# First stage of a hybrid attention block with a turn for every step, and tokens turned over by transposing DMAs

## The chip, the cores and the metric

The kernel runs on the eight cores of one Trainium2 chip. Each core takes one batch and one parity of query blocks: it normalises and projects all keys of its batch (33 blocks of 128 tokens, the first holding the meta tokens) and computes the outputs of 16 of them. No data pass between cores. The metric is the device time of the slowest core, as a median over runs.

## The reference

A decoder block with two attention branches on the same normalised input:

```
u = rmsnorm(h, g_pre);  cq, ckv, k_pe, z_mla, fq, fk, fv, f_logit, z_fox, gate_a, gate_b = split(u @ w_in)
q  = rmsnorm(cq) @ w_uq;  k_nope, v = rmsnorm(ckv) @ w_ukv        # 16 heads, latent ranks 256 and 128
MLA: softmax(causal([q_nope, rope(q_pe)] . [k_nope, rope(k_pe)])) @ v
FoX: softmax(causal(fq . fk + cum(t) - cum(s))) @ fv,  cum = cumsum(log_sigmoid(f_logit + b))
mixed = (sig(gate_a) * ((MLA * silu(z_mla)) @ W_a) + sig(gate_b) * ((FoX * silu(z_fox)) @ W_b)) @ w_out
out = h + rmsnorm(mixed, g_post)
```

## The kernel before

**Stages.** The first stage reads x block by block, normalises it, turns it over into uT (features on partitions, 8 x 128, by token), and forms the latents (432 columns: cq, ckv, k_pe, forget logits). The attention stage then runs 16 units (8 pairs of heads, MLA and FoX in turn), each a list of score groups: scores on TensorE, exp on ScalarE, values on TensorE, with projections of the coming units put between them by a planner that gives every group a budget of columns (`attention_plan`, line 135). Branch projections and the output stage follow.

**The first stage.** Each engine has a loop of its own over `TURNS` = 39 turns (`tensor_preamble` line 482, `scalar_preamble` 743, `vector_preamble` 861, `pool_preamble` 1123, `sync_preamble` 1288). The steps of one block, written out by hand, are:

- SyncE loads x into one of five buffers xs (line 1302), once the block five earlier is normalised and squared.
- ScalarE squares it and sums (line 751). GpSimd adds epsilon and raises to the power -1/2 (lines 1129 and 1131).
- VectorE multiplies by scale and gain into one of two buffers xn (line 872), in turn i for block i - 1.
- TensorE transposes the eight 128 x 128 squares into PSUM (line 527), in turn i for block i - 1; ScalarE copies them into uT (line 719), at the end of its turn.
- TensorE forms the latents (line 494), in turn i for block i - 2: 432 columns for a core's own (even) blocks, 176 for the others. ScalarE squares them (lines 769 and 770), in the same turn and ahead of the copy of uT; GpSimd scales (lines 1137 and 1139); VectorE writes the scaled latents and the rest (lines 910, 911, and a copy), for block i - 3; TensorE transposes them (line 505) and VectorE copies them out.
- Every four blocks GpSimd rotates k_pe (lines 1115 to 1121), TensorE transposes it (line 519), and SyncE stores it to memory (line 1315). It is read back for all key tiles after block 23 and after block 32 (line 1326).

Between them, from turn 14 on, stand the projections of the first MLA pair (`early`), one in each turn, into two more PSUM banks; keys and the first part of the queries are copied by ScalarE, the rest by VectorE. VectorE also computes the rotation's angles in the first turns, ScalarE their sine in turn 6; in turn 13 SyncE stores the transposed tables (line 1306), waits for them, and loads them to all rows (line 1311). GpSimd loads the pair's weights in turn 1 and waits for them (lines 1179 to 1187), and writes the column of ones of the values (line 1103, whole tile) in turn 3. The first score group (line 624) comes on TensorE behind all 39 turns.

What sets the order is each engine's own queue and the counts of semaphores that it waits for. SyncE's queue is one as well: its loop waits in front of each DMA, and what is behind it waits too.

## Time and profile before

| | us |
|---|---|
| median of 3 runs | 2026.08 |
| lowest, highest | 2025.7, 2231.64 |
| the profiled execution | 2027.68 |
| its span on the slowest core (5) | 2026.6 |
| spans of the other cores | 2020.1 to 2024.6 |

| engine | busy us | share |
|---|---|---|
| TensorE | 1867.0 | 92% |
| ScalarE | 1338.7 | 66% |
| VectorE | 921.4 | 45% |
| GpSimd | 463.5 | 23% |

The page cuts the span into 40 slices of 50.7 us. TensorE's busy tenths begin 2 6 6 6 9 9 9 and stay at 9 until near the end; the clock granted to it is 9 7 9 7 9 9 in tenths in the first slices. The mean clock of the slowest core is 0.979, of the others 0.982 to 0.986. The first stage fills the first three slices and a part of the fourth.

### The profile page before, as it was taken

The numbers are of one execution on the slowest core, as the hardware profiler recorded it, in microseconds if no ns is written. First come the engines' busy times: TensorE is split into PE (matmuls) and PEld (weight loads), VectorE is DVE, ScalarE is ACT, GpSimd is POOL, SyncE is SP. The second block draws the span as 40 slices with busy tenths as digits, with TensorE's granted clock in tenths as the row PEclk, the third lists the DMA queues.
The fourth block names the chain that finished last, engine by engine and source line by source line (L and its number), as shares of the span: only waits on it lengthen the run. The fifth ranks groups of instructions, "written<-read, shape, count | busy, mean of one in ns | idle before, by whom it ended". The sixth has DMA issues, their size and how long they took to land.

```text
span 2026.6 us, 34438 instructions; the slowest of 8 cores (2020.1 to 2026.6 us)
## 1 busy us (share of the span) xinstructions
PE 1867.0 (92%) x11239; PEld 949.9 (47%) x11239; DVE 921.4 (45%) x1523; ACT 1338.7 (66%) x1569; POOL 463.5 (23%) x735
## 2 busy tenths in 40 slices
PE   2666999999999999999999999999999998899998
PEld 1443544454445444544544454445445544444443
DVE  4575435543643364447344643554365332221127
ACT  3684677777777787778777777777777785511123
POOL 4574112111221122111111211211121111112432
PEclk9797999999999999999999999999999998999999
DMA  5542001100110010010001000110010022055318
GB/s 153 147 131 38 24 4 30 17 7 6 27 18 6 6 27 17 6 27 9 15 9 24 13 14 6 27 20 7 6 27 8 6 89 37 3 138 105 51 25 288
DMA packets 47085, 82.07 MB, mean 40 GB/s; under 512 B 10816, under 2 KB 24640, under 8 KB 46720
## 3 DMA queue, kind: packets, MB, share of 16 engines
q1 hardware_dynamic: 32016, 56.43, 8.9%
q0 software_dynamic: 14896, 23.43, 7.4%
q8 instruction: 96, 1.57, 0.3%
q14 instruction: 77, 0.63, 0.1%
HBM read 85.17 MB, written 18.11 MB: 51 GB/s over the span
## 4 chain that ended last, share of the span: by engine, by line
PE 77%; DVE 9%; issue 5%; ACT 4%; DMA 3%; POOL 2%; SPq 0%; DVEq 0%; ACTq 0%; POOLq 0%
PE ST L624 20%; PE OP L641 19%; PE PJ L578 6%; PE PJ L573 5%; PE PJ L553 5%; DVE REGM L832 3%; PE PJ L582 3%; PE OP L686 2%; PE ST L688 2%; PE PJ L688 2%; PE ST L686 2%; PE PJ L494 2%; ACT PTR L799 2%; DVE SM L969 1%; DVE SM L973 1%
## 5 line engine op out<-in xcount | busy, mean ns | idle before, releaser
L799 ACT ACTIVATE PTR<-ST 128x1024 bf16<-128x1024 f32 x1152 | 1149.4, 1024 | 401.3 <-PE ST L624 382.9
L832 DVE CAST REGF<-PJ 64x512 bf16<-64x512 f32 (+2 forms) x280 | 183.3, 655 | 459.1 <-PE PJ L573 187.7
L641 PE MATMUL OP<-PTR,REGF 128*128 128x512 bf16 (+3 forms) x1344 | 343.9, 348 | 11.2 <-POOL PTR L1212 8.7
L624 PE MATMUL ST<-REGM 128*128 128x512 bf16 (+3 forms) x1344 | 346.0, 351 | 8.4 <-ACT PTR L799 7.4
L624 PE MATMUL ST<-REGF 68*128 68x512 bf16 (+3 forms) x1344 | 344.4, 348 | 4.2 <-ACT PTR L799 0.9
L641 PE MATMUL OP<-PTR,REGM 128*128 128x512 bf16 (+3 forms) x1344 | 344.8, 350 | 2.3 <-DVE SM L977 2.3
L1212 POOL TENSOR_SCALAR_AFFINE_SELECT PTR<-PTR 128x128 bf16<-128x128 bf16 (+1 forms) x256 | 104.1, 407 | 756.8 <-ACT PTR L799 751.5
L641 PEld LDWEIGHTS OP<-PTR,REGF 128*128 128x128 bf16 x1344 | 123.9, 97 | 140.1 <-issue 19.1
L641 PEld LDWEIGHTS OP<-PTR,REGM 128*128 128x128 bf16 x1344 | 125.2, 98 | 130.1 <-issue 11.4
L624 PEld LDWEIGHTS ST<-REGF 68*128 68x128 bf16 x1344 | 117.5, 97 | 131.6 <-issue 42.3
L624 PEld LDWEIGHTS ST<-REGM 128*128 128x128 bf16 x1344 | 115.4, 98 | 126.5 <-issue 48.0
L832 DVE CAST REGM<-PJ 64x512 bf16<-64x512 f32 (+3 forms) x253 | 162.9, 653 | 22.5 <-PE PJ L567 14.1
L578 PEld LDWEIGHTS PJ<-WT,uT 128*128 128x128 bf16 x2112 | 131.0, 98 | 36.4
L578 PE MATMUL PJ<-WT,uT 128*128 128x128 bf16 x2112 | 144.8, 219 | 0.0
L1246 POOL TENSOR_TENSOR SM<-SM,REGM 64x512 bf16<-64x512 f32 x64 | 73.7, 1151 | 280.2 <-DVE SM L977 280.2
L573 PE MATMUL PJ<-uT,WT 128*128 128x512 bf16 (+1 forms) x576 | 137.2, 361 | 0.1
L553 PE MATMUL PJ<-uT,WT 128*128 128x512 bf16 x488 | 128.5, 379 | 8.8 <-DVE REGM L832 8.8
L1246 POOL TENSOR_TENSOR SM<-SM,REGF 64x512 bf16<-64x512 f32 x64 | 73.7, 1151 | 245.8 <-DVE SM L977 216.5
L969 DVE STREAM_TRANSPOSE SM<-OP 64x512 f32<-64x512 f32 x128 | 91.3, 713 | 55.0 <-PE OP L641 52.9
L973 DVE STREAM_TRANSPOSE SM<-R 64x512 f32<-64x512 f32 x128 | 90.4, 706 | 13.5
L977 DVE TENSOR_TENSOR SM<-OP,SM 64x512 f32<-64x512 f32 x128 | 88.2, 689 | 17.8 <-DVE SM L973 11.1
L494 PE MATMUL PJ<-REGF,uT 128*128 128x176 bf16 (+1 forms) x264 | 51.3, 351 | 46.6 <-ACT uT L719 34.0
(168 smaller groups left out, 1628.5 us busy)
## 6 DMA issues: line engine op xcount, KB each, us to landing
REGF<-xl SPq DMA_DIRECT2D x33, 512.0 KB, 4.2
WT<-w_grp POOLq DMA_DIRECT2D x56, 256.0 KB, 5.3
og_rows<-SM SPq DMA_DIRECT2D x64, 128.0 KB, 1.7
REGM<-xl SPq DMA_DIRECT2D x16, 512.0 KB, 6.1
out<-REGF SPq DMA_DIRECT2D x22, 256.0 KB, 4.0
REGM<-og_rows SPq DMA_DIRECT2D x8, 512.0 KB, 8.4
REGF<-og_rows SPq DMA_DIRECT2D x8, 512.0 KB, 15.1
out<-SM SPq DMA_DIRECT2D x10, 256.0 KB, 3.1
```

Of the source, the lines that this page charges most:

```text
L494: t = te.matmul(PJX[b][:, c0:432], lhsT=uT[:, c, blk * 128:(blk + 1) * 128], rhs=WL[:, c, c0:432], start=(c == 0), stop=(c == 7))
L553: t = te.matmul(out, lhsT=(WZM if p.mla else WF["z"])[:, c, :], rhs=urhs(c, p.i), start=(c == 0), stop=(c == 7))
L573: t = te.matmul(out[:, 0:tn], lhsT=WF["k"][:, c, :], rhs=uT[:, c, t0:t0 + tn], start=(c == 0), stop=(c == 7))
L578: t = te.matmul(out[:, j * 128:(j + 1) * 128], lhsT=uT[:, cc, blk * 128:(blk + 1) * 128], rhs=WF["v"][:, cc, :], start=(cc == 0), stop=(cc ...
L624: t = te.matmul(ST[s][:, bank, at:at + n], lhsT=key_block(G, blk)[0:rows, :], rhs=query_tile(G)[0:rows, G.M * 512 + off:(G.M + 1) * 512], ...
L641: t = te.matmul(OP[G.slot_o][:, off:512], lhsT=value_block(G, blk), rhs=PT[G.n % 4][:, c0:c0 + n], start=(G.first and j == 0), stop=(G.las ...
L799: ae.activation(out=PT[it.n % 4], in_=ST[it.n % 2][:, :, :].rearrange("p a b -> p (a b)"), func=AF.Exp, scale=float(MLA_SCALE if it.mla el ...
L832: ve.tensor_copy(out=out, in_=in_).then_inc(*dve_done.up(*event))
L969: ve.transpose(out=RT[drow, :], in_=OP[G.slot_o][drow, :]).then_inc(*dve_done.up(("rt0",) + key))
L973: ve.transpose(out=RT[drow, :].rearrange("p (b c) -> p b c", c=32), in_=R16[drow, :].unsqueeze(2).broadcast_to([64, 16, 32])).then_inc(*dv ...
L1212: ge.affine_select(out=p, in_=p, pattern=[[0, len(at)], [1, 128]], compare_op=ALU.is_ge, fill=0.0, base=0, channel_multiplier=-1).then_inc ...
L1246: ge.tensor_tensor(out=OGS[slot][orow, :], in0=TMP[orow, :], in1=(SZM if it.mla else SZF)[orow, tok], op=ALU.mult).then_inc(*pool_done.up( ...
```

## The change

The stage gets 40 turns and each step of a block a turn of its own: TensorE's latents stay in turn i for block i - 2, ScalarE's squares of them move to block i - 3, GpSimd's scale to i - 3, VectorE's scaling to i - 4 (ahead of the normalising in its turn), TensorE's transposes of the latents to i - 5, and the copies to i - 6. TensorE's transposes of normalised tokens and ScalarE's copies into uT are gone: SyncE issues one transposing DMA for each block, from xn straight into uT. x has four buffers in place of five, xn four in place of two. The constants' DMAs are issued by ScalarE in place of SyncE, and ScalarE runs one small square ahead of the first x. The early projections begin a turn later and the third class is put into four turns; the query copies of ScalarE go to VectorE. The weights of the first pair are loaded in turn 4, the column of ones is a fill but for two blocks, and is written in turn 0. The turns stand in the planner's list: 37 of them ahead of the first score group, the last three behind the first three groups, in which no other work is placed.

```diff
-TURNS = NB + 6
-kps_turn = {b0 + n + 4: r for r, (b0, n) in enumerate(RUNS)}
+TURNS = NB + 7
+JOIN = NB + 3
+KPS_TURN = {b0 + n + 5: r for r, (b0, n) in enumerate(RUNS)}
...
-            early[8 * c + 14 + e] = proj(*it, early=True)
+            turn = (15 + e, 23 + e, 31 + (e // 2 if e < 4 else e - 2))[c]
+            early.setdefault(turn, []).append(proj(*it, early=True))
...
+    for i in range(JOIN + 1):
+        plan.append(("turn", i))
+    turn = JOIN + 1
...
+                if turn < TURNS:
+                    plan.append(("turn", turn))
+                    turn += 1
...
+                if turn < TURNS:
+                    continue
...
-    xs = [view(REGF, 4096 * i, [128, 1024], F32) for i in range(5)]
-    xn = [view(REGF, 20480 + 2048 * i, [128, 1024], BF16) for i in range(2)]
+    xs = [view(REGF, 4096 * i, [128, 1024], F32) for i in range(4)]
+    xn = [view(REGF, 16384 + 2048 * i, [128, 1024], BF16) for i in range(4)]
...
+    ut_in = [signal("ut_in%d" % i) for i in range(4)]
...
-        by_act = p.pair == 0 and p.mla and p.c < 3 and (p.kind == "k" or p.kind == "q" and u == p.uses[0][0])
+        by_act = p.pair == 0 and p.mla and p.c < 3 and p.kind == "k"
...
-            if 0 <= i - 1 < NB:
-                blk = i - 1
-                qt.wait_ge(dve_done, ("xn", blk))
-                if blk >= 2:
-                    qt.wait_ge(act_done, ("ut", blk - 2))
-                pjv = ST[blk % 2][:, 0, :].bitcast(BF16).rearrange("p (c t) -> p c t", c=8)
-                for c in range(8):
-                    t = te.transpose(out=pjv[:, c, :], in_=xn[blk % 2][:, c * 128:(c + 1) * 128], identity=ident_bf[:, :])
-                t.then_inc(*pe_done.up(("ut", blk)))
...
+    def tensor_turn(i, freed, made):
+        if i == 0:
+            qt.wait_ge(consts_made, "all")
+        if 0 <= i - 5 < NB:
+            blk = i - 5
+            qt.wait_ge(dve_done, ("lat", blk))
+            if blk >= 2:
+                qt.wait_ge(dve_done, ("c", blk - 2))
+            if i - 2 in KPS_TURN:
+                qt.wait_ge(dve_done, ("kps", KPS_TURN[i - 2]))
+            tp = OP[blk % 2][:, :].bitcast(BF16)
+            for j in range(0 if own(blk) else 2, 3):
+                t = te.transpose(out=tp[:, j * 128:(j + 1) * 128], in_=LT[blk % 2][:, j * 128:(j + 1) * 128], identity=ident_bf[:, :])
+            t.then_inc(*pe_done.up(("c", blk)))
+        if 0 <= i - 2 < NB:
+            blk = i - 2
+            b = blk % 2
+            qt.wait_ge(wl_in, "all")
+            qt.wait_ge(ut_in[blk % 4], blk)
+            if blk >= 2:
+                qt.wait_ge(dve_done, ("lat", blk - 2))
+            c0 = 0 if own(blk) else 256
+            for c in range(8):
+                t = te.matmul(PJX[b][:, c0:432], lhsT=uT[:, c, blk * 128:(blk + 1) * 128], rhs=WL[:, c, c0:432], start=(c == 0), stop=(c == 7))
+            t.then_inc(*pe_done.up(("lat", blk)))
             freed[b] = (dve_done, ("lat", blk))
-        freed["o0"] = freed["o1"] = (dve_done, ("kps", 8))
...
+        for p in early.get(i, []):
+            tensor_proj(Part(p, 0, matmuls(p)[0]), freed, made)
+        freed["o0"] = (dve_done, ("c", NB - 1))
+        freed["o1"] = (dve_done, ("kps", 8))
...
-                qt.wait_ge(act_done, ("ut", 8 * p.i + 8))
...
-            qt.wait_ge(act_done, ("ut", NB - 1))
...
-            if 0 <= i - 1 < NB:
-                blk = i - 1
-                qa.wait_ge(pe_done, ("ut", blk))
-                pjv = ST[blk % 2][:, 0, :].bitcast(BF16).rearrange("p (c t) -> p c t", c=8)
-                scalar_copy(uT[:, :, blk * 128:(blk + 1) * 128], pjv, ("ut", blk))
...
+    def scalar_turn(i):
+        if i == 0:
+            for k, (dst, src, n) in enumerate([(invf_b, invf, 16), (fb_b, fb, 16)]):
+                ae.dma_start(out=dst[:, :], in_=src.broadcast_to([128, n])).then_inc(*consts_in.up(k, 16))
+            ae.dma_start(out=pos_t[:, :], in_=posv[:, :]).then_inc(*consts_in.up("pos", 16))
+            ae.dma_start(out=valid_t[:, :], in_=validv[:, :]).then_inc(*consts_in.up("all", 16))
+            ae.dma_start(out=gq_b, in_=gq.broadcast_to([128, 256])).then_inc(*gains_in.up("gq", 16))
+            ae.dma_start(out=gkv_b, in_=gkv.broadcast_to([128, 128])).then_inc(*gains_in.up("all", 16))
+            qa.wait_ge(consts_made, "all")
+            ae.activation(out=sqj[:, 0:4], in_=mhalf[:, :], func=AF.Square).then_inc(*act_done.up("first"))
+        if i < NB:
+            qa.wait_ge(x_in[i % 4], i)
+            qa.wait_ge(act_done, ("sq", i - 1) if i else "first")
+            if i >= 4:
+                qa.wait_ge(act_done, ("lsq", i - 4))
+            ae.activation(out=sqj, in_=xs[i % 4], func=AF.Square, scale=1.0 / 32.0, accum_out=stat[:, i * 8:i * 8 + 1]).then_inc(*act_done.up(("sq", i)))
...
+        for p in early.get(i - 1, []):
+            if p.kind in "kz":
+                scalar_proj(p)
+        if 0 <= i - 3 < NB:
+            blk = i - 3
+            s0 = blk * 8 + 3
+            L = PJX[blk % 2]
+            qa.wait_ge(pe_done, ("lat", blk))
+            qa.wait_ge(act_done, ("sq", min(i, NB - 1)))
+            if blk:
+                qa.wait_ge(act_done, ("lsq", blk - 1))
+            if own(blk):
+                ae.activation(out=sqj[:, 0:256], in_=L[:, 0:256], func=AF.Square, scale=1.0 / 16.0, accum_out=stat[:, s0:s0 + 1]).then_inc(*act_done.up(("lsq0", blk)))
+            ae.activation(out=sqj[:, 256:384], in_=L[:, 256:384], func=AF.Square, scale=float(1.0 / np.sqrt(128.0)),
+                          accum_out=stat[:, s0 + 1:s0 + 2]).then_inc(*act_done.up(("lsq", blk)))
...
+                elif it.n == 3:
+                    qa.wait_ge(dve_done, ("lat", NB - 1))
+                    qa.wait_ge(pe_done, ("kps", 8))
+                else:
+                    qa.wait_ge(act_done, ("lsq", NB - 1))
...
+    def vector_turn(i, sz):
+        if 0 <= i - 4 < NB:
+            vector_latent(i - 4)
+        if 0 <= i - 1 < NB:
+            blk = i - 1
+            qv.wait_ge(x_in[blk % 4], blk)
+            qv.wait_ge(gpre_in, "all")
+            qv.wait_ge(pool_done, ("rs", blk))
+            if blk >= 4:
+                qv.wait_ge(ut_in[blk % 4], blk - 4)
+            ve.scalar_tensor_tensor(out=xn[blk % 4], in0=xs[blk % 4], scalar=stat[:, blk * 8 + 2:blk * 8 + 3], in1=gpre_b,
+                                    op0=ALU.mult, op1=ALU.mult).then_inc(*dve_done.up(("xn", blk)))
+        if 1 <= i <= 5:
+            for step in range(3 * i - 3, min(3 * i, 14)):
+                vector_angles(step)
...
+        if 0 <= i - 6 < NB:
+            blk = i - 6
+            tp = OP[blk % 2][:, :].bitcast(BF16)
+            qv.wait_ge(pe_done, ("c", blk))
...
+            if own(blk):
+                m = (blk - 2) // 2
+                vector_copy(cqnT[:, :, m * 128:(m + 1) * 128], tp[:, 0:256].rearrange("p (c t) -> p c t", c=2), ("c0", blk))
+            vector_copy(ckvnT[:, blk * 128:(blk + 1) * 128], tp[:, 256:384], ("c", blk))
...
+        for p in early.get(i - 1, []):
+            if p.kind != "k":
+                vector_proj(p, sz)
...
     def pool_ones(tile, b0, b1, event):
-        ge.tensor_scalar(out=tile[:, b0:b1, 64:128], in0=valid_t[:, b0:b1].unsqueeze(2).broadcast_to([128, b1 - b0, 64]), scalar1=2.0, scalar2=None,
-                         op0=ALU.mult).then_inc(*pool_done.up(event))
+        for k, (c0, c1) in enumerate([(b0, min(b1, 2)), (max(b0, 2), b1)]):
+            if c0 >= c1:
+                continue
+            if k:
+                ge.memset(tile[:, c0:c1, 64:128], 2.0).then_inc(*pool_done.up(event))
+            else:
+                ge.tensor_scalar(out=tile[:, c0:c1, 64:128], in0=valid_t[:, c0:c1].unsqueeze(2).broadcast_to([128, c1 - c0, 64]), scalar1=2.0, scalar2=None,
+                                 op0=ALU.mult).then_inc(*pool_done.up((event, 0)))
...
+    def pool_turn(i):
+        if i == 0:
+            qg.wait_ge(consts_made, "all")
+            qg.wait_ge(consts_in, "all")
+            pool_ones(VM, 0, NB, "vones_m")
+        if i < NB:
+            col = stat[:, i * 8:i * 8 + 3]
+            qg.wait_ge(act_done, ("sq", i))
+            ge.tensor_scalar(out=col[:, 1:2], in0=col[:, 0:1], scalar1=RMS_EPS, scalar2=None, op0=ALU.add).then_inc(*pool_done.up(("ms", i)))
+            qg.wait_ge(pool_done, ("ms", i))
+            ge.tensor_tensor(out=col[:, 2:3], in0=col[:, 1:2], in1=mhalf[:, 0:1], op=ALU.pow).then_inc(*pool_done.up(("rs", i)))
+        if 0 <= i - 3 < NB:
+            blk = i - 3
+            s0 = blk * 8 + 3 + (0 if own(blk) else 1)
+            s1 = blk * 8 + 5
+            qg.wait_ge(act_done, ("lsq", blk))
+            ge.tensor_scalar(out=stat[:, s0:s1], in0=stat[:, s0:s1], scalar1=RMS_EPS, scalar2=None, op0=ALU.add).then_inc(*pool_done.up(("lms", blk)))
+            qg.wait_ge(pool_done, ("lms", blk))
+            ge.tensor_tensor(out=stat[:, s0 + 2:s1 + 2], in0=stat[:, s0:s1], in1=mhalf[:, 0:s1 - s0], op=ALU.pow).then_inc(*pool_done.up(("lrs", blk)))
+        if i + 1 in KPS_TURN:
+            pool_rope(KPS_TURN[i + 1])
+        if i == 4:
+            pool_latent_weights(0)
+            pool_gate_weights(0)
+        if i == TURNS - 1:
+            qg.wait_ge(dve_done, ("lat", NB - 1))
...
+            pool_ones(VF, 0, 25, "vones_f0")
...
+    def sync_turned(blk):
+        qs.wait_ge(dve_done, ("xn", blk))
+        se.dma_start_transpose(out=uT[:, :, blk * 128:(blk + 1) * 128], in_=xn[blk % 4]).then_inc(*ut_in[blk % 4].up(blk, 16))
     def sync_preamble():
-        for k, (dst, src, n) in enumerate([(invf_b, invf, 16), (fb_b, fb, 16)]):
-            se.dma_start(out=dst[:, :], in_=src.broadcast_to([128, n])).then_inc(*consts_in.up(k, 16))
-        se.dma_start(out=pos_t[:, :], in_=posv[:, :]).then_inc(*consts_in.up("pos", 16))
-        se.dma_start(out=valid_t[:, :], in_=validv[:, :]).then_inc(*consts_in.up("all", 16))
         for i in range(TURNS + 4):
             if i == 1:
                 se.dma_start(out=gpre_b, in_=gpre.broadcast_to([128, D])).then_inc(*gpre_in.up("all", 16))
-                se.dma_start(out=gq_b, in_=gq.broadcast_to([128, 256])).then_inc(*gains_in.up("gq", 16))
-                se.dma_start(out=gkv_b, in_=gkv.broadcast_to([128, 128])).then_inc(*gains_in.up("all", 16))
             if i < NB:
-                if i >= 5:
-                    qs.wait_ge(dve_done, ("xn", i - 5))
-                    qs.wait_ge(act_done, ("sq", i - 5))
-                se.dma_start(out=xs[i % 5], in_=xl_b[i, :, :]).then_inc(*x_in[i % 5].up(i, 16))
-            if i == 13:
+                if i >= 4:
+                    sync_turned(i - 4)
+                    qs.wait_ge(act_done, ("sq", i - 4))
+                se.dma_start(out=xs[i % 4], in_=xl_b[i, :, :]).then_inc(*x_in[i % 4].up(i, 16))
+            elif i < NB + 4:
+                sync_turned(i - 4)
+            if i == 14:
                 qs.wait_ge(act_done, "cs")
                 for j in range(4):
                     se.dma_start(out=csd.rearrange("f (q j) t -> f q j t", j=4)[:, :, j, :], in_=CSX[32 * j:32 * j + 32, :].rearrange("f (q t) -> f q t", q=4)).then_inc(*cs_saved.up(j, 16))
...
-                if i == b0 + n + 9:
+                if i == b0 + n + 10:
```

## Rows read from the trace of the kernel before

**Rows 1.** Busy time by stretch: PE, PEld, DVE, ACT, POOL, clock, DMA share, GB/s.

```profile
60.00:80.00 20.00, 14.52 (x87) 10.10 (x86) 9.41 (x22) 11.49 (x29) 9.66 (x20) 0.51 0.64 119
...
120.00:140.00 20.00, 12.85 (x113) 8.24 (x113) 14.27 (x31) 16.52 (x38) 16.38 (x30) 1.00 0.45 153
...
74.00:76.00 2.00, 0.83 (x8) 0.56 (x6) 1.28 (x1) 1.44 (x4) 1.72 (x3) 0.50 1.02 131
```

**Rows 2.** Timeline of four steady turns: start, length, engine, line, [idle before].

```profile
124.58 1.29 DVE L872 SCALAR_TENSOR_TENSOR REGF<-REGF,stat 128x1024 bf16<-128x1024 f32 x1 [2.06 <-POOL stat L1131]
...
128.30 1.62 PE L494 MATMUL PJ<-REGF,uT 128*128 128x432 bf16 x8 [1.15 <-ACT uT L719]
...
130.07 0.38 ACT L769 ACTIVATE PTR<-PJ 128x256 bf16<-128x256 f32 x1 [0.99 <-PE PJ L494]
...
130.69 1.02 ACT L719 ACTIVATE uT<-ST 128x1024 bf16<-128x1024 bf16 x1
...
132.00 0.77 PE L494 MATMUL PJ<-REGF,uT 128*128 128x176 bf16 x8 [0.61 <-ACT uT L719]
...
139.11 1.28 DVE L872 SCALAR_TENSOR_TENSOR REGF<-REGF,stat 128x1024 bf16<-128x1024 f32 x1 [1.15 <-POOL stat L1131]
```

**Rows 3.** Timeline of the start: second block of x, weights, column of ones.

```profile
23.09 1.06 ACT L751 ACTIVATE PTR<-REGF 128x1024 bf16<-128x1024 f32 x1 [6.64 <-DMA REGF<-xl]
...
25.45 1.28 DVE L872 SCALAR_TENSOR_TENSOR REGF<-REGF,stat 128x1024 bf16<-128x1024 f32 x1 [4.68 <-POOL stat L1131]
...
29.65 0.41 POOL L1187 TENSOR_SCALAR WT<-WT 128x64 bf16<-128x64 bf16 x1 [3.20 <-DMA WT<-w_uq]
...
36.86 5.59 POOL L1103 TENSOR_SCALAR REGM<-valid_t 128x2112 bf16<-128x2112 f32 x1
```

**Rows 4.** Timeline of the stage's end: last normalisation, last latents, first score.

```profile
153.66 1.28 DVE L872 SCALAR_TENSOR_TENSOR REGF<-REGF,stat 128x1024 bf16<-128x1024 f32 x1 [2.06 <-POOL stat L1131]
...
158.26 3.04 PE L494 MATMUL PJ<-REGF,uT 128*128 128x432 bf16 x8 [0.95 <-DVE REGM L832]
...
167.93 0.60 PE L624 MATMUL ST<-REGM 128*128 128x512 bf16 x2
```

**Rows 5.** Timeline of POOL and DVE through one turn.

```profile
147.59 0.22 POOL L1129 TENSOR_SCALAR stat<-stat 128x1 f32<-128x1 f32 x1
...
147.96 0.56 POOL L1131 TENSOR_TENSOR stat<-stat,mhalf 128x1 f32<-128x1 f32 x1
...
148.78 1.27 DVE L872 SCALAR_TENSOR_TENSOR REGF<-REGF,stat 128x1024 bf16<-128x1024 f32 x1
148.91 1.22 POOL L1137 TENSOR_SCALAR stat<-stat 128x1 f32<-128x1 f32 x1 [0.39 <-ACT PTR L770]
...
150.28 0.56 POOL L1139 TENSOR_TENSOR stat<-stat,mhalf 128x1 f32<-128x1 f32 x1
...
150.81 0.45 POOL L1115 TENSOR_TENSOR SM<-WT,REGF 128x128 f32<-128x128 f32 x1
```

**Rows 6.** Group by shape, first 175 us: busy us, mean ns, idle before, releaser.

```profile
L527 PE MATMUL ST<-ident_bf,REGF 128*128 128x128 bf16 x264 | 25.1, 251 | 23.0 <-DVE REGF L872 23.0
```

**Rows 7.** Timeline of SyncE's queue: start, length, line, DMAs issued.

```profile
64.65 2.56 SPq L1306 DMA_DIRECT2D cs_rows<-SM  x4
68.78 3.58 SPq L1311 DMA_DIRECT2D REGM<-cs_rows  x8
...
144.08 2.04 SPq L1326 DMA_DIRECT2D REGM<-kpe_rows  x4
```

**Rows 8.** DMA issues of the page and of the first 230 us: KB, us to landing.

```profile
og_rows<-SM SPq DMA_DIRECT2D x64, 128.0 KB, 1.7
...
REGM<-cs_rows SPq DMA_DIRECT2D x8, 128.0 KB, 5.9
...
REGM<-kpe_rows SPq DMA_DIRECT2D x4, 192.0 KB, 3.6
```

**Rows 9.** The page's DMA queues: packets, MB, share of 16 engines.

```profile
q1 hardware_dynamic: 32016, 56.43, 8.9%
```

223 lines of the change are left out of this document (59 added, 164 removed).

## The prediction

> **What bounds the stage.** I read the slices first: TensorE is at 90% or more from about 170 us on, so only the first stage, which ends with the first score at 167.93 us [rows 4], can give much. Then the stretches of that stage: at 120 to 140 us no engine is full (TensorE 12.9 of 20 us, VectorE 14.3, ScalarE 16.5, GpSimd 16.4) and the DMA engines are at 0.45 [rows 1]. So turns wait in a ring. The timeline shows it: normalised tokens start at 124.58 and, four turns on, at 139.11, thus 3.63 us a turn [rows 2]. TensorE's latents (1.62 us) were released by ScalarE's copy of uT, ScalarE's squares of the latents by those latents, and ScalarE's next copy stands behind the squares in the same queue [rows 2]. An even block costs 1.02 + 0.3 + 1.62 + 0.15 + 0.6 = 3.7 us round this ring (copy, hand-over, latents, hand-over, squares), an odd one with 0.77 us of latents [rows 2] about 2.65; the early projections fill the rest up to 3.63.
>
> From the second normalisation (25.45 us [rows 3]) to the last (153.66 us [rows 4]) 31 turns take 128 us, 4.1 each. What exceeds 3.63 is a weight load that GpSimd waits for (3.20 us, about 5.4 with the issues around it [rows 3]), the column of ones (5.59 us on GpSimd [rows 3]) and a stretch at half TensorE clock: 60 to 80 us ran at 0.51 granted, its 1.2 GHz level [rows 1], where an even block's latents last 3.04 us as at 158.26 [rows 4]. The tail from last normalisation to first score is 14.3 us [rows 4].
>
> **Removed, at no direct price.** TensorE loses 264 transposes, 25.1 us [rows 6]; ScalarE 33 copies of 1.02 us [rows 2], 33.7 us, and the copies of three query parts (six of some 0.6), which VectorE takes over, about 4 us of its 20 or more idle. With 5.5 turns in 20 us [rows 1] ScalarE drops from 3.0 to about 2.0 us a turn, TensorE from 2.3 to 1.6. Neither sets the new turn; the ring through uT is gone, and the question is what closes next.
>
> **GpSimd and VectorE.** A GpSimd operation asked for while VectorE normalises x waits for it: at 148.91 a scale that otherwise takes 0.22 lasted 1.22 us and ended with VectorE's 1.27 us [rows 5]. So a GpSimd turn is at least 1.28 blocked + 0.22 + 0.56 (token scale) + 0.22 + 0.65 (latent scale, one or two columns) + about 0.4 (rotation, four operations of 0.3 to 0.45 each fourth turn) = 3.33 us [rows 5]. If its work never met the normalising it would be 2.05, and VectorE would bind: 14.3 us in 5.5 turns [rows 1] are 2.6, with the query copies 2.7, with a hand-over 2.85. The row at 148.91 is the rule wherever both want to run, so I take **3.35** and keep 2.85 as the lower end.
>
> **The new ring.** VectorE normalises block i-1 behind the latents of block i-4. So three turns hold: normalising 1.28, the transposing DMA L, latents 1.2 in the mean, squares 0.6, scale 0.9, scaling the latents 0.8 (VectorE's 2.6 less 1.28 and some 0.5 of other copies), and six hand-overs of 0.15 to 0.3 as above, 1.2, less 0.2 where they overlap: 5.8 + L. No row shows a transposing DMA. Nearest rows for 256 KB: 128 KB out of SBUF in 1.7 us [rows 8] is the low end; 192 KB in 256-byte runs, which are also the runs of this source, in 3.6; 128 KB behind its like in 5.9 [rows 8]. By run length and size I take L = 3.6: (5.8 + 3.6) / 3 = 3.1 us, hidden under GpSimd's 3.35. At 1.7 it is 2.5, hidden too; at 5.9 it is 3.9 and binds. DMA engines: 512 KB of x cost 1.7 us of all sixteen (8.9% of 2026.6 for 56.4 MB [rows 9]); 256 KB at the same rate 0.85 more, at three times that price 2.5: 2.5 to 4.2 a turn, under 3.35 at the middle. SyncE issues one x load and one transpose a turn: present issues take 0.45 to 0.64 us each [rows 7], together under 1.3; an issue would have to last 2.7 to bind.
>
> A rule of the Trainium skill speaks on this (Advanced Engine Details and Errata, X-Bar Transpose): transposing DMAs run as fast as ordinary ones; by that L lies at my middle row and nothing changes. The other page stands with the rivals.
>
> **SyncE's queue, a new wait.** So far only x loads, four blocks ahead, stood behind the position tables. Now transposes do. In turn 14 SyncE issues four stores, waits for them, and issues eight loads: 64.65 to 72.36 us, 7.7 us [rows 7], while the next normalised block is ready after 3.35. That is 4.4 late, and the eight loads then fill the DMA engines (share 1.02 at 74 to 76 us [rows 1]; 5.9 us to land [rows 8]), in front of the transpose on the same queue. Bounds 3 and 14 us; I take **9**. Before the end the rotary rows (store, wait, four loads of 192 KB issued in 2.04 us [rows 7], landing in 3.6) stand the same way ahead of blocks 31 and 32: 0 to 7, I take **3**.
>
> **Start and end.** The constants' DMAs leave SyncE's queue for ScalarE's: x goes out four issues of some 0.45 us earlier [rows 7], 1.9 us, and block 1, whose landing released ScalarE at 23.09 [rows 3], is normalised at 23.5. ScalarE had nothing to do then, so its six issues are hidden; so is the table load, now ahead of x. The weights move from turn 1 to 4; GpSimd still waits out their landing with the latent scales behind it: 4 of the 5.4 us remain (0 to 5.4). The ones become a fill of about 2 us ahead of the first x, hidden by the wait for it. The half clock costs 1.4 us more per even block, 0.7 a turn, against a slack of 0.2 in the three-turn ring: some 2 us in all. Tail: 1.28 + 3.6 + 1.6 (latents of 32) + 1.9 (last early gate projection) + 1.1 (transposes, hand-overs) = 9.5 us.
>
> **Sum.** 23.5 + 31 x 3.35 (103.9) + 9 + 3 + 4 + 2 + 9.5 = 154.9 us for the first score, against 167.9: 13.0 earlier. Turns 37 to 39 now run between the first three score groups, worth about 2. The attention behind keeps its work and its order. The profiled execution took 2027.7 (span 2026.6), so 2012.7; its distance to the median of 2026.1 is 1.6, so **2011**.
>
> **Rivals.** *Faster* (chance 0.18): GpSimd's work falls beside the normalising, turns take 2.85, and SyncE's delays half vanish: 31 x 0.5 + 6 = 21 less, 1990, at the very best 1983. For it: 16.4 of 20 us of GpSimd [rows 1] contain the blocking. Against it: that blocking.
>
> *No gain in the turn* (0.22): L is 5.9, or DMA engines carry 3.9 us a turn: 31 x 0.57 = 18 more, 2029. For it: the engines stood at 1.0 behind many small pieces [rows 1]. Against: the 192 KB loads with 256-byte runs land in 3.6 [rows 8].
>
> *Slower* (0.13): a transposing DMA moves its eight squares of 128 by 128 one after another, each at the price of the shortest transfer, 1.7 us [rows 8]: L = 13.6, a turn (5.8 + 13.6) / 3 = 6.5, 31 x 3.1 = 97 more, **2108**. It decides from 5.14 us a turn, L = 9.6. For: no row shows a transpose, and VectorE has nothing else to do but wait for it. Against: ordinary transfers of this size use all sixteen engines at once. The Trainium skill's page VectorE: DVE Perf Modes (The three transpose paths) gives 1309 ns for a 128 by 128 square by DMA beside 390 on TensorE, and prefers TensorE where PSUM will do; eight in a row would be an estimated 10.5 us, a turn of 5.4, and about 2076. TensorE's eight here take 0.6 us.
>
> *Not what it says* (0.01): the transpose runs as a copy of two-byte pieces. 192 KB are 768 runs and land in 3.6 us [rows 8], so 131,072 pieces take some 600 us a block, 20 ms in all.
>
> The forecast itself, 1999 to 2022, holds 0.46.
>
> **Numbers.** 2011; range 1983 (the faster case at its best) to 2046 (L and both SyncE delays at their upper ends: 2011 + 18 + 5 + 4 + 1, and 7 for a ring that waits behind other work). Left out is the slower case, 0.14. About 2% is what a measurement here can tell from no change: below 1985.6 lies a third of the faster case, 0.06; above 2066.6 the slower, 0.14; within 0.80.
>
> **What would show it.** Right: normalisations 3.2 to 3.5 us apart at 120 to 140 us with GpSimd its releaser; a gap of about 9 us near turns 14 to 16 that ends in TensorE waiting for the uT DMA; transposes landing in 3 to 4 us; the first score near 155. Wrong: L over 5.7, TensorE's latents waiting for uT's DMA in every turn, x landing late behind transposes, or the first score over 20 us earlier but given back to a lower clock later.

## The result and the profile after

The changed kernel takes 2040.51 us (median of 5 runs, 2039.49 to 2226.29) where the kernel before, in runs beside it, takes 2026.08: a ratio of **1.0068**, 95% interval 1.0052 to 1.0083. It is 0.7% slower; forecast was 0.7% faster (2011). Where a median below is far from what its ratio says, disturbed runs are in the median, and the ratio leaves them out. The profiled execution took 2040.22 us, its slowest core 2 a span of 2039.2.

This is the busy time of the stage by stretch on core 2 (columns as in [rows 1]):

```profile
60.00:80.00 20.00, 9.67 (x48) 5.84 (x46) 8.97 (x23) 9.17 (x27) 11.94 (x25) 0.59 0.85 177
80.00:100.00 20.00, 9.22 (x42) 4.95 (x43) 8.23 (x21) 6.31 (x17) 7.90 (x14) 0.60 0.99 201
...
120.00:140.00 20.00, 14.46 (x67) 7.67 (x67) 15.16 (x36) 11.07 (x29) 12.68 (x25) 0.67 0.76 201
```

No engine is full. At 120 to 140 us TensorE and VectorE are a little busier than in [rows 1] (14.46 against 12.85 us, 15.16 against 14.27), ScalarE and GpSimd less busy. The DMA engines went from 0.45 to 0.76, and stood at 0.99 at 80 to 100 us. The granted clock at 120 to 140 us is 0.67 here and 1.00 in [rows 1]; but cores differ in it, and the fair figure is the mean of the eight cores over 80 to 140 us: 0.91 before, 0.69 after. The timeline of one turn on the same core answers [rows 2] and [rows 5]:

```profile
133.34 1.24 SPq L1304 DMA_TRANSPOSE uT<-REGF  x1
...
136.88 1.28 DVE L877 SCALAR_TENSOR_TENSOR REGF<-REGF,stat 128x1024 bf16<-128x1024 f32 x1
...
137.05 1.20 POOL L1152 TENSOR_SCALAR stat<-stat 128x1 f32<-128x1 f32 x1
...
137.39 3.04 PE L517 MATMUL PJ<-REGF,uT 128*128 128x432 bf16 x8 [1.81 <-DMA uT<-REGF]
```

TensorE waits for the transposing DMA and then runs the latents at its 1.2 GHz level, 3.04 us instead of 1.62 [rows 2]. GpSimd's scale is blocked beside VectorE as forecast (1.20 us). Where the chain of waits goes round once through the DMA (start, length, what):

```profile
98.60 1.29 DVE REGF L877
99.96 5.91 DMA uT<-REGF
106.11 3.05 PE PJ L517 x8
110.86 0.73 POOL stat L1154
112.60 1.20 DVE REGF L877
```

These are 14.0 us for three turns. The page's queue line and the issues (KB, median us to landing) answer [rows 8, 9]:

```profile
q1 hardware_dynamic: 66000, 64.84, 11.9%
...
REGF<-xl SPq DMA_DIRECT2D x33, 512.0 KB, 5.3
...
uT<-REGF SPq DMA_TRANSPOSE x33, 3.9
```

SyncE's queue around the position tables answers [rows 7]; the transpose that is issued at 80.65 lands at 87.2:

```profile
70.20 2.97 SPq L1320 DMA_DIRECT2D cs_rows<-SM  x4
76.49 3.60 SPq L1325 DMA_DIRECT2D REGM<-cs_rows  x8
80.13 0.42 SPq L1329 DMA_DIRECT2D kpe_rows<-SM  x1
80.65 1.29 SPq L1304 DMA_TRANSPOSE uT<-REGF  x1
```

The start (first the issue of the last constants on ScalarE's queue, then GpSimd, VectorE, and the first weights in turn 4):

```profile
2.46 1.88 ACTq L746 DMA_DIRECT2D valid_t<-validv  x1
18.94 0.58 POOL L1116 TENSOR_SCALAR REGM<-valid_t 128x128 bf16<-128x128 f32 x1 [14.59 <-DMA valid_t<-validv]
...
22.37 1.28 DVE L877 SCALAR_TENSOR_TENSOR REGF<-REGF,stat 128x1024 bf16<-128x1024 f32 x1 [22.37 <-POOL stat L1146]
...
43.50 0.40 POOL L1199 TENSOR_SCALAR WT<-WT 128x64 bf16<-128x64 bf16 x1 [6.95 <-DMA WT<-w_uq]
```

All experiments are read by one table, from the starts of the normalisations (n0 is the first, n32 the last) and of the first score in each kernel's timelines. Each entry is the median over the 8 cores, us; "rest" is a core's span less its first score. Two of its columns decide most: n16 to n32 is the steady turn (16 of them), n12 to n16 holds the tables' wait.

```
kernel                     n0   0-5  5-12 12-16 16-32 tail  score   rest
before                    18.0  26.9  27.9  17.0  61.6 14.3  164.5 1858.2
after                     22.1  25.6  24.6  25.3  64.2 11.4  173.1 1862.9
turns alone, PE           23.1  23.9  32.4  18.5  72.4  9.6  179.8 1861.4
small x                   22.8  20.7  23.0  23.5  62.9 11.4  165.1 1863.8
one square                31.9  21.5  23.3  22.6  61.7 12.0  173.3 1864.5
tables by ScalarE         21.8  24.5  25.2  17.1  67.4 10.9  166.7 1861.2
warm                      22.7  22.4  24.2  25.9  64.5 14.0  176.4 1863.0
four banks                22.9  26.1  25.6  23.5  64.5 12.1  173.7 1863.5
xn first                  23.6  23.0  23.8  22.4  64.5 14.2  170.8 1864.8
start                     17.0  24.8  25.8  24.6  64.9 11.2  169.6 1860.4
both rings                22.4  22.8  23.2  21.6  59.5 14.7  163.7 1863.6
all                       16.6  21.0  24.4  14.9  61.7 14.6  153.1 1862.7
DMA alone, old turns      18.1  26.7  27.3  26.6  64.0 15.4  178.5 1858.8
before, two repairs       18.4  24.8  28.6  16.9  61.7 14.3  163.1 1857.0
all, small x              17.6  20.8  23.6  13.7  60.9 15.0  151.6 1863.3
```

Before and after compare so: the first score is 8.6 us later and the rest 4.7 us longer, 13.3 of the 14.4 us between the medians. Of the stage, the start gives +4.1, the tables +8.3, the steady turns +2.6 where I had forecast a gain, and the turns 0 to 12 and the tail take 7.5 back (medians of stretches don't add up exactly).

The rest is longer because the first score is no longer the same milestone. TensorE's timeline of before behind the first score at 167.93 [rows 4] (core 5), then of after (core 2); L641 and L642 are the first values:

```profile
168.62 1.06 PE L624 MATMUL ST<-REGM 128*128 128x512 bf16 x2
...
173.60 1.06 PE L641 MATMUL OP<-PTR,REGM 128*128 128x512 bf16 x2
```

```profile
175.39 0.38 PE L625 MATMUL ST<-REGM 128*128 128x512 bf16 x1 [1.79 <-DVE REGM L928]
177.51 0.33 PE L506 MATMUL OP<-ident_bf,REGF 128*128 128x128 bf16 x3 [1.74 <-DVE REGM L838]
...
177.84 0.89 PE L625 MATMUL ST<-REGM 128*128 128x512 bf16 x2
179.26 0.27 PE L533 MATMUL OP<-ident_bf,PTR 128*32 128x128 bf16 x1 [0.52 <-POOL PTR L1134]
179.46 1.03 PE L625 MATMUL ST<-REGM 128*128 128x512 bf16 x2
...
185.25 1.06 PE L642 MATMUL OP<-PTR,REGM 128*128 128x512 bf16 x2
```

Before, the second score follows 0.7 us behind the first; after, the last turns stand between the scores (L506, L533), each with its wait. The first values show what it costs: they start 5.7 us behind the first score before and 9.9 us behind it after (medians of the cores), and from them to the end both kernels take the same, 1852.6 and 1853.2 us. The twelve kernels with the new plan of turns (after included) all have a rest of 1860.4 to 1864.8 us, the three with the old plan 1857.0 to 1858.8, whoever does the transposes; their first values come 9.7 to 10.1 and 5.1 to 5.7 us behind the first score. So the 2.9 us that the tail is shorter were not won: from the last normalisation to the first values before takes 19.9 us and after 21.2.

### The profile page after: what moved, and what is told of

It reads as the page before. It is cut to its first block, busy times and chain, and to the rows that moved or that the text cites. A ratio compares the mean times of both kernels' runs of the same rounds, so it can differ in the third digit from the quotient of the medians.

```text
span 2039.2 us, 33613 instructions; the slowest of 8 cores (2031.8 to 2039.2 us)
## 1 busy us (share of the span) xinstructions
PE 1844.1 (90%) x10770; PEld 934.4 (46%) x10975; DVE 918.9 (45%) x1529; ACT 1306.9 (64%) x1531; POOL 454.1 (22%) x737
## 3 DMA queue, kind: packets, MB, share of 16 engines
q1 hardware_dynamic: 66000, 64.84, 11.9%
## 4 chain that ended last, share of the span: by engine, by line
PE 73%; DVE 11%; issue 5%; DMA 5%; ACT 3%; POOL 2%; SPq 0%; DVEq 0%; ACTq 0%; POOLq 0%
PE ST L625 19%; PE OP L642 19%; PE PJ L580 6%; PE PJ L575 5%; PE PJ L556 5%; DVE REGM L838 3%; PE PJ L584 3%; PE ST L691 2%; PE PJ L691 2%; PE OP L689 2%; PE ST L689 2%; ACT PTR L806 2%; DMA uT<-REGF 2%; DVE SM L974 1%; DVE SM L978 1%
## 5 line engine op out<-in xcount | busy, mean ns | idle before, releaser
L642 PE MATMUL OP<-PTR,REGF 128*128 128x512 bf16 (+3 forms) x1277 | 329.2, 347 | 16.2 <-POOL PTR L1224 9.4
L642 PE MATMUL OP<-PTR,REGM 128*128 128x512 bf16 (+3 forms) x1319 | 340.0, 350 | 3.6 <-DVE SM L982 2.7
L625 PE MATMUL ST<-REGM 128*128 128x512 bf16 (+3 forms) x1270 | 329.8, 349 | 13.9 <-ACT PTR L806 5.8
L642 PEld LDWEIGHTS OP<-PTR,REGF 128*128 128x128 bf16 x1344 | 124.0, 97 | 141.1 <-issue 19.9
L642 PEld LDWEIGHTS OP<-PTR,REGM 128*128 128x128 bf16 x1344 | 125.3, 98 | 131.0 <-issue 12.3
L517 PE MATMUL PJ<-REGF,uT 128*128 128x176 bf16 (+1 forms) x264 | 60.6, 394 | 93.9 <-DMA uT<-REGF 68.0
L556 PE MATMUL PJ<-uT,WT 128*128 128x512 bf16 x488 | 128.5, 379 | 9.0 <-DVE REGM L838 9.0
## 6 DMA issues: line engine op xcount, KB each, us to landing
REGF<-og_rows SPq DMA_DIRECT2D x8, 512.0 KB, 14.9
```

What stands on the lines that cost most here:

```text
L556: t = te.matmul(out, lhsT=(WZM if p.mla else WF["z"])[:, c, :], rhs=urhs(c, p.i), start=(c == 0), stop=(c == 7))
L625: t = te.matmul(ST[s][:, bank, at:at + n], lhsT=key_block(G, blk)[0:rows, :], rhs=query_tile(G)[0:rows, G.M * 512 + off:(G.M + 1) * 512], ...
L642: t = te.matmul(OP[G.slot_o][:, off:512], lhsT=value_block(G, blk), rhs=PT[G.n % 4][:, c0:c0 + n], start=(G.first and j == 0), stop=(G.las ...
```

## The experiments

Each ratio is against the kernel before, in runs beside it. Theory names are those of the expectations, each explained there. Line numbers differ a little between these kernels.

**1. The new turns alone.** The transposes go back to TensorE, the copies to ScalarE, at the end of its turn.

```diff
-            qt.wait_ge(ut_in[blk % 4], blk)
+            qt.wait_ge(act_done, ("ut", blk))
...
+            for c in range(8):
+                t = te.transpose(out=pjv[:, c, :], in_=xn[blk % 4][:, c * 128:(c + 1) * 128], identity=ident_bf[:, :])
+            t.then_inc(*pe_done.up(("ut", blk)))
...
+            qa.wait_ge(pe_done, ("ut", blk))
+            scalar_copy(uT[:, :, blk * 128:(blk + 1) * 128], pjv, ("ut", blk))
```

> The new turns alone: the changed kernel with the transposing DMAs taken out again; TensorE transposes and ScalarE copies as before, but each in the new order of turns, with the constants, weights and ones where the change put them. Theory A (the transposing DMAs cost the time: they take part in a ring of three turns and load the DMA engines): without them x, tables and constants meet no transposes; ScalarE is at about 3.0 us a turn and GpSimd at 3.35, so turns of about 3.4 us, first score near 160 us, time 2012 to 2022, below the kernel before. Rival B (the moved start costs it: constants landing at 18.8 us, weights waited for in turn 4, tables on SyncE's queue): these stay, and the time stays at 2035 to 2042.

Measured: 2045.08 us, ratio 1.0094 (1.0076 to 1.0111), first score 179.8. Both theories' figures are passed. The new turns with the old operations are slower than the change itself: 4.5 us a turn where before had 3.85. The tables' wait is gone (18.5), as the transposes are off SyncE's queue. TensorE's latents group over 80 to 140 us on core 6 (busy, mean ns, idle before and what ended it):

```profile
L517 PE MATMUL PJ<-REGF,uT 128*128 128x176 bf16 (+1 forms) x106 | 20.4, 344 | 20.6 <-DVE WT L854 12.3 <-ACT REGM L731 3.7 <-DVE REGM L854 2.5
```

The latents wait mostly for VectorE's last read of the latents two blocks back (WT, 12.3 of 20.6 us): for a PSUM bank, of which there are two, while squares and scaling have moved one turn later. In before they waited for the copy of uT [rows 2]. So the DMAs are not all of the loss, and the turns' order by itself costs. How much of the 4.5 us is the bank is not shown, as ScalarE's queue holds its squares and the copies of uT in the same turn.

**2. Small x.** Loads of x fetch 64 of 1024 columns from block 4 on.

```diff
-                se.dma_start(out=xs[i % 4], in_=xl_b[i, :, :]).then_inc(*x_in[i % 4].up(i, 16))
+                xc = 1024 if i < 4 else 64
+                se.dma_start(out=xs[i % 4][:, 0:xc], in_=xl_b[i, :, 0:xc]).then_inc(*x_in[i % 4].up(i, 16))
```

> The changed kernel, but from block 4 on only 64 of the 1024 columns of x are loaded (the rest of a buffer keeps older tokens, so the output is not the reference's); every transposing DMA and every other instruction stays. Theory A1 (the DMA engines are full, and a transpose lands late because it shares them with x): landing falls from 3.9 us in the median and 5 to 6.5 on the chain to about 3, turns from 4.0 to 3.4 us, time 2012 to 2022. Rival A2 (the transposing DMA is slow by itself, the ring holds without x): landing stays above 3.7, turns at 3.8 to 4.0, time 2032 to 2040.

Measured: 2032.77 us, ratio 1.0029 (1.0016 to 1.0042), first score 165.1, 8 us before that of after. The DMA view:

```profile
uT<-REGF SPq DMA_TRANSPOSE x33, 2.8
```

The flight falls from 3.9 to 2.8 us, but the steady turn only from 4.01 to 3.93: most of the 8 us come out of turns 0 to 5 (4.9), where x is awaited, and of n5 to n16 (3.4). The landing is as theory A1 had it, the turn and the time as rival A2 had them. The loads of x cost about 8 us in the stage, and aren't what holds the steady turn.

**3. One square of eight.** The DMA turns over one 128 by 128 square; VectorE fills the rest of uT first.

```diff
-        se.dma_start_transpose(out=uT[:, :, blk * 128:(blk + 1) * 128], in_=xn[blk % 4])...
+        se.dma_start_transpose(out=uT[:, 0:1, blk * 128:(blk + 1) * 128], in_=xn[blk % 4][:, 0:128])...
+        ve.memset(uT[:, 1:8, :], 0.01).then_inc(*dve_done.up("filled"))
```

> The changed kernel, but each transposing DMA moves one of the eight squares of 128 by 128, and VectorE fills the other seven parts of uT with a constant ahead of the first turn (that part of the computation is left out). Same number of DMAs and waits. Theory A (size of the transposes): landing falls to 2 to 2.5 us, the DMA engines lose 1.6 us a turn, issue on SyncE perhaps too; turns 3.4 us, time 2008 to 2020. If eight squares are moved one after another, landing falls by seven eighths of what exceeds a fixed 2 us. Rival (a fixed cost per transposing DMA, its issue of 1.24 us and its wait): landing above 3.5, time above 2032.

Measured: 2042.5 us, ratio 1.0078 (1.0061 to 1.0096); but the fill delays the first normalisation from 22.1 to 31.9 us, so the time alone misleads and the stretches decide. The DMA view:

```profile
q1 hardware_dynamic: 36432, 57.27, 9.7%
...
uT<-REGF SPq DMA_TRANSPOSE x33, 2.9
```

One square lands in 2.9 us, between the two theories' figures, and eight in 3.9: the other seven take 1.0 us together, so that no square costs the 1.7 us of the slower rival, and its mechanism falls. The steady turn is 3.86 instead of 4.01. The packets fall by 29568, that is 896 a transpose or 128 for each of seven squares.

**4. The tables through ScalarE's queue.** Stores in turn 10, one load a turn in turns 12 to 19.

```diff
-                    se.dma_start(out=csd.rearrange("f (q j) t -> f q j t", j=4)[:, :, j, :], ...
+        if i == 10:
+            qa.wait_ge(act_done, "cs")
+                ae.dma_start(out=csd.rearrange("f (q j) t -> f q j t", j=4)[:, :, j, :], ...
+        if 12 <= i < 20:
+            ae.dma_start(out=CSN[r0:r0 + 16, :], ...
```

> The changed kernel, but the position tables' four stores (turn 10) and eight loads (turns 12 to 19, one each) are issued by ScalarE, so no transpose waits behind them on SyncE's queue. Theory S (the queue): the gap between SyncE's transposes at 68.3 and 80.7 us and the late landing after it vanish; 8 to 12 us less, time 2028 to 2033. Rival (the same bytes load the engines wherever they are issued): under 3 us, time 2036 to 2040.

Measured: 2037.88 us, ratio 1.0055 (1.0037 to 1.0073). n12 to n16 falls from 25.3 to 17.1: the tables' wait on SyncE's queue cost **8.2 us** there, within a microsecond of my 9. But the steady stretch grew by 3.2 us, so that the median first score comes 6.4 us earlier, and the first scores lie between 161.95 and 176.29; the slowest core sets the time, and the 2.6 us that it gains are the rival's figure.

**5. A warmer TensorE.** Six more matmuls of 432 columns, results unused, behind each block's latents.

```diff
+            for c in range(6):
+                te.matmul(ST[0][:, 0, 0:432], lhsT=ident_bf[:, :], rhs=WL[:, c, 0:432], start=True, stop=True)
```

> The changed kernel with six more matmuls of 432 columns behind the latents of each block, into a PSUM bank that the stage does not use (their result is read by nobody). Theory C (the clock): TensorE, having lost the transposes, is granted its 1.2 GHz level in most of the stage (0.50 to 0.75 granted, even blocks' latents 3.04 instead of 1.62 us), and these latents are a link of the ring of two turns (latents, squares, scale, scaling, and the bank is free for the block after next) and of the ring of three. With the engine busier the clock should be granted at 0.9 to 1.0, turns 0.5 to 0.7 us shorter, first score 15 us earlier, time 2022 to 2030. Rival (the level does not follow the extra work, or the extra work delays the next transposes of latents by what it gains): clock under 0.8, time 2037 to 2045.

Measured: 2049.35 us, ratio 1.0111 (1.008 to 1.0143), first score 176.4. The page's group of the latents:

```profile
L517 PE MATMUL PJ<-REGF,uT 128*128 128x176 bf16 (+1 forms) x264 | 44.6, 318 | 80.8 <-DMA uT<-REGF 62.9
```

It was 60.6 us at 394 ns in after, so a busier TensorE does get more clock (mean granted 0.980 to 0.985 over the span, from 0.970 to 0.976) and faster latents; and the time is above both theories' figures. The steady turn stays at 4.03, though the clock at 120 to 140 us was granted at 0.99 (mean of the cores; 0.77 in after). But in the chain of its slowest core over 85 to 150 us the extra matmuls themselves stand for 16.3%, and the landing rose to 4.5 us in the median. So the run shows that more clock bought by more work gains nothing; what the clock alone costs stays open, since no run had the one without the other.

**6. Four banks for the latents.** Blocks go round PJ 0, PJ 1 and a half of each ST.

```diff
-            if blk >= 2:
-                qt.wait_ge(dve_done, ("lat", blk - 2))
+            if blk >= 4:
+                qt.wait_ge(dve_done, ("lat", blk - 4))
...
-                t = te.matmul(PJX[b][:, c0:432], ...
+                t = te.matmul(LB[blk % 4][:, c0:432], ...
```

> The changed kernel with the latents in four PSUM banks in turn instead of two (the two that the removed transposes left empty are taken), so a block's latents wait for the block four before, not two. Theory P (two-turn ring through PSUM): the changed order keeps a block's latents in PSUM one turn longer than before with the same two banks, and in the chain latents follow VectorE's copy of the block two earlier after 7.9 us, 3.95 a turn. With four banks turns fall to the three-turn ring, about 3.6 us, time 2024 to 2032. Rival T (the three-turn ring through the transposing DMA binds alone): within 3 us of the changed kernel, 2036 to 2042.

Measured: 2059.17 us, ratio 1.0078 (1.0049 to 1.0107). The steady turn is 4.03, no gain: theory P does not hold for this edit alone. With the bank free, the chain runs through the DMA (core 7):

```profile
102.24 1.29 DVE REGF L880
103.59 4.76 DMA uT<-REGF
108.49 3.06 PE PJ L518 x8
113.24 0.72 POOL stat L1157
114.98 1.19 DVE REGF L880
```

That is 12.7 us for a circle whose latents run at half clock.

**7. Normalise first.** VectorE normalises block i-1 before it scales the latents of block i-4.

```diff
     def vector_turn(i, sz):
-        if 0 <= i - 4 < NB:
-            vector_latent(i - 4)
...
             ve.scalar_tensor_tensor(out=xn[blk % 4], ...
+        if 0 <= i - 4 < NB:
+            vector_latent(i - 4)
```

> The changed kernel with VectorE normalising block i-1 ahead of scaling the latents of block i-4 in its turn, where the change put it behind. Theory T (three-turn ring: scaling of block i-4, normalising of i-1, transposing DMA, latents, squares, scale): it is cut, and the ring left spans four turns; turns 3.5 us or less unless PSUM's two banks hold them, time 2022 to 2032. Theory P (PSUM's two banks): the scaling that frees a bank now comes 1.3 us later in each turn; turns get no shorter or longer by 0.3 to 0.6, time 2040 to 2058.

Measured: 2037.47 us, ratio 1.0046 (1.0028 to 1.0064), first score 170.8, between the two theories; the steady turn stays at 4.03. Now the chain (core 6) doesn't touch a transposing DMA from 85 to 150 us. Two circles of it, of which `PE ST L556` is an early projection:

```profile
109.20 2.52 PE PJ L517 x8
...
114.20 1.58 POOL stat L1154
116.95 3.04 PE PJ L517 x8
119.98 1.82 PE ST L556 x8
...
123.27 1.32 POOL stat L1152
124.72 0.73 POOL stat L1154
126.01 0.34 DVE REGF L916
126.61 2.84 PE PJ L517 x8
```

From 109.20 to 116.95 and on to 126.61 are two turns each: latents, their squares, GpSimd's scale (1.58 and 1.32, blocked by the normalising), VectorE's scaling, and the latents that take the bank: 7.75 and 9.66 us. In the second the projection (1.82 us) and ScalarE's copy of it stand in front of the squares. So there are **two rings of nearly equal length**, one of three turns through the DMA and one of two turns through the two banks, and either can have an early projection in it. Experiments 6 and 7 each opened one and found the other.

**8. The start.** Constants back on SyncE's queue; the first weights asked for in turn 1, waited for in turn 10.

```diff
-        if i == 4:
-            pool_latent_weights(0)
+        if i == 1:
+            ge.dma_start(out=WMS[:, 0:256], in_=w_ukv[0, :, :]).then_inc(*wms_in.up((0, 0), 16))
+            ge.dma_start(out=WMS[:, 256:768], in_=w_uq[0, :, :]).then_inc(*wms_in.up((0, 1), 16))
             pool_gate_weights(0)
+        if i == 10:
+            qg.wait_ge(wms_in, (0, 1))
```

> The changed kernel with the start mended: the constants' DMAs back on SyncE's queue ahead of x, as before, and the first pair's weights issued in turn 1 and waited for only in turn 10, so that GpSimd never stands for them (in the changed kernel VectorE idles 8.6 us at 39 to 48 us behind that wait, and the first normalisation starts at 22.4 us against 18.1 before). Theory St: 7 to 11 us less, time 2028 to 2033. Rival (what is gained at the start is waited for later, since x itself lands late): under 3 us, 2036 to 2040.

Measured: 2038.17 us, ratio 1.0045 (1.003 to 1.0061). The first normalisation comes at 17.0 instead of 22.1; of these 5.1 us the first score keeps 3.5. By the ratios it gains 4.7 us on the changed kernel, between the two theories.

**9. Both rings.** The edits of experiments 6 and 7 together.

> The changed kernel with two edits at once: VectorE normalises block i-1 before it scales the latents of block i-4, and the latents go round four PSUM banks instead of two. Each edit alone left a turn at 3.9 to 4.06 us, with the other ring in the chain. Theory Q (two rings of nearly equal length, each hides the other): with both opened a full circle is one of four turns, xn 1.28 + issue and flight of the transpose 5.1 + latents 3.04 + latent squares 1.1 + GpSimd 0.8 + scaling 0.65 = 12.0 us, 3.0 a turn, so that the turn falls to 3.3 to 3.5 us (VectorE's and GpSimd's work), the stretch from the 16th to the 32nd normalisation from 64.6 to 53 to 57 us, the first score from 173 to 159 to 164 and the time to 2024 to 2031. Theory R (it is the DMA engines, busy 0.75 to 1.0 of the stage, that pace the turns, whatever the order): the turn stays at 3.8 to 4.1 us, the first score at 168 to 173, the time at 2034 to 2041.

Measured: 2046.77 us, ratio 1.0027 (1.0013 to 1.0042), which is 2033 us beside a before of 2027.56. The steady turn is **3.72** us, from 4.01, and the first score comes at 163.7, 9.4 us before that of after. This lies between the two theories' figures (3.3 to 3.5; 3.8 to 4.1), nearer to the second for the turn and at the upper edge of the first for the first score. What is shown is that the two edits together do what neither did alone (4.03 and 4.03); that a full circle of 3.0 us a turn would leave only VectorE's and GpSimd's work is not.

**10. All repairs.** Experiments 4, 6, 7 and 8 together.

> The changed kernel with both rings opened as in the run before (VectorE normalises first, four PSUM banks for the latents), and with the three repairs outside the turn: the rotary tables are stored and loaded through ScalarE's queue, the constants come through SyncE's queue again, and the first weights are asked for in turn 1 and waited for in turn 10. The parts tried alone took 7.7 us (tables) and 5 us (start) off the stage. If they add up, the first score comes 12 us earlier than with the two rings alone: near 148 to 153 under theory Q, and a time of 2014 to 2022, under the kernel before at 2026; near 158 to 163 and 2026 to 2032 under theory R. If the parts do not add (whatever is repaired, the chain moves to the next ring and the stage keeps its length), the first score stays above 164 and the time above 2033.

Measured: **2020.8 us, ratio 0.9971 (0.9958 to 0.9984)**: faster than the kernel before by 0.3% and than the changed one by some 1%. The first score comes at 153.1, at the upper edge of theory Q; the time is at its upper side because of the rest of 1862.7. n12 to n16 is down at 14.9. The parts add: 10.6 us between the first scores of experiments 9 and 10, where 4 and 8 alone gave 6.4 and 3.5. The steady turn is 3.86 us, not the 3.72 of experiment 9: in experiment 4 too this stretch grew as the tables' stretch shrank, so part of the tables' price is moved, not removed.

**11. The DMA alone, in the old turns.** The mirror of experiment 1, made from the kernel before: only the transposes move; four x buffers instead of five, and four of normalised tokens instead of two.

```diff
-                qt.wait_ge(act_done, ("ut", blk))
+                qt.wait_ge(ut_in[blk % 4], blk)
...
-                for c in range(8):
-                    t = te.transpose(out=pjv[:, c, :], ...
-                scalar_copy(uT[:, :, blk * 128:(blk + 1) * 128], pjv, ("ut", blk))
...
+                    sync_turned(i - 4)
```

> The kernel before, with its own turns, its own order on every engine and its own start, in which only the transposes of the normalised tokens move: SyncE issues a transposing DMA for each block, TensorE's eight transposes and ScalarE's copy go (four x buffers instead of five, four of normalised tokens instead of two, as in the change). The mirror of the run that put TensorE's transposes back into the changed turns (turn 4.5 us, 2045). Theory T (the new turns are what costs: latent squares and scaling one turn later with two PSUM banks): with the old turns the DMA is a gain, the copy's ring is gone and the turn falls from 3.85 us to 3.4 to 3.6, the first score from 164.4 to 158 to 162, less whatever the tables' wait puts back (8 us), and the time is 2018 to 2030. Theory R (the DMA engines pace the turn): the turn is 3.9 to 4.1 us and with the tables' wait the first score is at 170 or later, the time 2034 to 2041.

Measured: 2042.88 us, ratio 1.0081 (1.0056 to 1.0105), first score 178.5. Theory T falls: the old turns don't make the DMA a gain. Against before: the start and turns 0 to 12 stay, the tables' wait adds 9.6, the steady turns 2.4 (4.00 each), the tail 1.1. The chain of core 2:

```profile
93.12 1.30 DVE REGF L856
94.48 3.64 DMA uT<-REGF
98.36 3.05 PE PJ L495 x8
```

The latents are at half clock here too, with a granted 0.67 at 80 to 100 us. Theory R's figures for the turn and the first score hold (its time, 2034 to 2041, is passed by 2 us), though experiment 9 shows that the order matters as well.

**12. The kernel before with two repairs.** Weights as in experiment 8, tables through ScalarE's queue (two loads a turn in turns 12 to 15), TensorE's transposes and old turns.

> The kernel before (TensorE's transposes, its own turns) with the two repairs of the version that gained: the first weights are asked for in turn 1 and waited for in turn 10, and the rotary tables go through ScalarE's queue (stores in turn 10, two loads a turn in turns 12 to 15). It tells whether that version's gain (2020.8 against 2027.6) is one of the change at all. Theory S (the repairs are worth the same anywhere): before has a gap of 7.4 us between its first two normalisations where 2 are needed, and its tables cost 1.5 us, so the first score comes 5 to 6 us earlier, near 159, and the time is 2020 to 2023, as with the DMAs. Theory D (the gain needs the DMAs and the opened rings; before has slack at its start that its ring of 3.9 us a turn takes back, and ScalarE is on that ring, so its twelve issues of 0.6 us cost 3 to 7 us): first score at 162 to 168, time 2025 to 2031.

Measured: 2025.96 us, ratio 0.9988 (0.9978 to 0.9999), first score 163.1, 1.4 us earlier. The first score and the time are in theory D's range (the ratio alone, 2.4 us, lies short of theory S's 3 to 6): steady turns 61.7 against 61.6, so that the gain of experiment 10 isn't one that the kernel before has for the asking. The two intervals overlap, so I call the lead of experiment 10 over this one likely (0.17% by the ratios) and not shown beyond doubt; of the first score the lead is 10.0 us, of which the longer rest gives 5.7 back.

**13. All repairs, small x.** Experiment 10 with the loads of experiment 2.

> The version that gained (both rings open, tables through ScalarE, constants through SyncE, weights waited for later) with loads of x that fetch only 64 of 1024 columns from block 4 on, so that the normalised values are wrong from there and the loads take a sixteenth of the DMA engines' time. Theory R2 (what is left of the turn, 3.86 us where VectorE and GpSimd need 3.3, is the DMA engines' share: 0.7 to 1.2 in the stage, flights of 4.5 to 6 us in the chain): the flight falls below 3.5 us, the turn to 3.3 to 3.4 us, the first score from 153 to 144 to 147 and the time to 2012 to 2016. Theory O (the turn is now GpSimd's and VectorE's own work and waits for each other, GpSimd's scale blocked 1.0 us instead of 0.4): the flight falls but the turn stays at 3.7 to 3.9 us, the first score at 150 to 153, the time at 2018 to 2021.

Measured: 2018.5 us, ratio 0.9951 (0.9933 to 0.9969), first score 151.6. The DMA views, first of experiment 10, then of this one:

```profile
uT<-REGF SPq DMA_TRANSPOSE x33, 4.6
```

```profile
uT<-REGF SPq DMA_TRANSPOSE x33, 3.4
```

The flight falls by 1.2 us and the steady turn from 3.86 to 3.81: theory O. So the loads of x are not what is left. GpSimd's work is a part of it, and so is the ring through the transposes, which stand for 20.8% of the slowest core's chain over 85 to 150 us. GpSimd's group of the latent scale over 80 to 135 us (core 4) and its stretch:

```profile
L1161 POOL TENSOR_TENSOR stat<-stat,mhalf 128x2 f32<-128x2 f32 (+1 forms) x15 | 16.2, 1081 | 2.2
```

```profile
80.00:100.00 20.00, 11.02 (x73) 6.87 (x73) 13.71 (x33) 11.59 (x34) 15.65 (x29) 0.90 0.58 105
```

The scale takes 1.08 us in the mean, 0.71 to 0.73 where VectorE leaves it alone, and GpSimd is busy 15.65 of 20 us. How the last 0.5 us of a turn above my 3.35 divide between this blocking, half-clock latents and the early projections in front of the normalising is left open.

## Why the prediction was wrong, step by step

On the profiled core 2 the first score starts at 175.39, 20.5 us behind the forecast of 154.9. It divides: the second normalisation at 25.8 against 23.5 (+2.3), the 31 turns 138.7 against 121.9 (+16.8), the tail 10.8 against 9.5 (+1.3). The rest of the run is 5 us longer than in before where I had 2 us less.

- **The turn, 3.35: the step that failed.** The forecast had GpSimd set the turn and the ring through the DMA hidden under it at 3.1 us. Measured is 4.01 (64.2 / 16), and of the 93.9 us that TensorE stood idle before its latents (core 2) 68.0 ended with the DMA's landing. The term "three turns = 5.8 + L" was mis-sized, in both parts. I took 1.2 us for the latents, which is the full clock; on core 2 most even blocks ran at 2.3 to 3.04 and odd ones at up to 1.38. I had priced the half clock at 2 us for the whole stage, as if only the stretch of [rows 1] at 0.51 had it; on core 2 it was 0.59 to 0.84 from 40 to 160 us. In the circle of 14.0 us shown above, 1.85 of the 4.6 us of excess are the latents, and 2.3 a flight of 5.91. The mean circle is shorter, 12.0 us, and its excess of 2.6 is not divided by any run; early projections, which my ring left out, are in it as well (1.74 us on TensorE at 124.03).
- **A second ring was not looked for.** The change moves squares and scaling of the latents one turn back and leaves them two PSUM banks. That ring was named nowhere in my working. It takes 7.75 us for two turns (experiment 7), and most of the latents' wait in experiment 1 is for it. Opening it together with the other gave 3.72 a turn (experiment 9), opening either alone nothing. That "the ring through uT is gone" was true, and worth nothing.
- **L = 3.6:** near in the median, 3.9 (2.8 without the x loads), and too short where it counts: in the chains shown it is 4.76 and 5.91. By the Trainium skill (Advanced Engine Details and Errata, X-Bar Transpose) transposing DMAs run as fast as ordinary ones: the flight agrees with that, 3.9 us against 3.6 for the 192 KB of [rows 8]; the engines' time doesn't. The queue's share rose from 8.9% of 2026.6 [rows 9] to 11.9% of 2039.2 us, 62 us of all sixteen, 1.9 us a transpose of 256 KB, against 0.85 at the rate of x. That lies within my 0.85 to 2.5, but x and transpose together, 3.6 us a turn, then leave little of a turn of 4.0, and x lands in 5.3 us.
- **SyncE's issues** under 1.3 us a turn: wrong, 1.24 + 0.53 = 1.8; it didn't bind.
- **The tables' wait, 9 us:** right (8.3; 8.2 came back in experiment 4). The remedy, another queue, was worth 2.6 us alone and more beside the others. The rotary rows' wait, 3, came too: on core 2 the latents of block 31 waited 3.01 us for their transpose.
- **The start:** wrong. "ScalarE had nothing to do then, so its six issues are hidden" looked at the issues and not at the landing: valid_t was awaited until 18.94 by the ones on GpSimd, which I had called hidden by the wait for x, with the scale of the first x behind them. Experiment 8 took 5.1 us off n0. The weights were awaited 6.95 us, against 4 of the 5.4.
- **GpSimd blocked by VectorE:** right as a mechanism (1.20 us at 137.05; 1.08 in the mean). It didn't set the turn of the change, but lengthens the bank ring.
- **Tail 9.5:** 11.4 in the median; and the overlap, +2 us, was wrong in sign. The last turns now stand between the score groups: the rest grew by 4.7 us in the median.
- **The rivals.** *No gain in the turn* (0.22; 2029) was the nearest: its turn of 3.9 was near the 4.01 measured and its cause half right, as the flight was 4.76 and 5.91 us in the chains shown; its time was short by the start and the rest. *Slower* (2108) fell with experiment 3: eight squares take 1.0 us longer than one. The 1309 ns a square of the Trainium skill (VectorE: DVE Perf Modes, The three transpose paths), in a row, would be an estimated 10.5 us; on core 2 no flight was longer than 6.8. *Faster* and *Not what it says* fell.

The range (1983 to 2046) held the time, and same (within 2%) was its likeliest class; the sign was wrong. That the time lies inside is luck in part: the upper end was added up from a longer L and longer waits on SyncE's queue, and neither the second ring nor the longer rest was in it.

## What to carry to other kernels

When an operation that bound a ring is removed, list every other ring that the stage has, with the number of its buffers, before the next bound is named: here two rings of 4 us a turn hid each other, so that neither edit alone shortened the turn and both together did. A step that moves one turn later holds what it reads for one turn more, so count the buffers of that too. A wait put on a shared queue, a landing (not an issue) ahead of the first work, and the clock of an engine that has just been relieved each belong in the sum; and the first operation of the next stage is a milestone only if nothing of the old stage stands behind it.

## What the runs showed of the hardware

- A transposing DMA of 128 by 1024 two-byte elements, from SBUF to SBUF, holds SyncE for 1.24 us (3.37 once, at 82.68 us, right behind the tables), against 0.53 for the ordinary load of x. It lands in 2.8 to 4.6 us in the median of a run, by what runs beside it, and in 2.7 to 6.8 us one by one on core 2 of the changed kernel. One square of 128 by 128 lands in 2.9.
- It moves 128 packets for each square and takes about 1.9 us of all sixteen DMA engines, twice the time of an ordinary 256 KB at the rate of x.
- The granted clock over 80 to 140 us (mean of the eight cores) was 0.91 before, 0.69 after, and 0.79 in experiment 1, which has the transposes on TensorE in the new turns. So a part of the fall goes with the removed transposes and a part with the longer turns. The latents' matmuls slowed from 351 to 394 ns in the mean of the group, and their busy time rose from 51.3 to 60.6 us (54.2 in experiment 1): against 25.1 us of removed work stand 9.3 us more in the work that stayed.
- The slower core decides: in experiment 4 the median core gained 6.4 us to its first score, and the kernel 2.6.
